# Where the first unit's bfloat16 weights in scratch come from: thirteen groups out of the weight buffers, or eight

### Which function is being tuned?

```python
def hybrid_layer(x, ...):
    h = rms_norm(x, pre_w)
    proj = h @ w_in                       # 2048 x 6016
    za, zb, zc, zd, gate = jnp.split(proj, SPLITS, axis=-1)
    ya = rwkv7_mixer(token_shift(za, mu), ...)
    yb = swa_sink_attention(zb, sinks)
    yc = pool_mixer(zc, pool_w, pool_scale)
    yd = spatial_gating(zd, ...)
    y = jnp.concatenate([ya, yb, yc, yd], axis=-1) * jax.nn.silu(gate)
    return x + rms_norm(y @ w_out, post_w)

def reference(x, ...):                    # x: (4, 2048, 2048) float32
    h = x
    for l in range(2):
        h = hybrid_layer(h, pre_norm_w[l], ..., w_in[l], ..., w_out[l])
    return h
```

### What was edited?

The condition `STORED` goes: in unit 0 every group but the O groups is now stored from its buffer to scratch, and every load that reuses a buffer of unit 0 waits for that store. The casts of Q, C, GD, VD and U from float32 leave `LATER`, and their five places leave `CAST_IN`; every other cast stays at its place.

```diff
@@ -534,8 +534,7 @@
     casts = [(0, g) for g, _ in GIN] + [(0, "O%d" % m) for m in range(4)]
     casts += [(1, g) for g in ("X", "A0", "A1", "A2", "A3", "C", "GA", "GB", "GC", "Q", "GD", "VD", "U", "O0", "O1", "O2", "O3")]
 
-    STORED = ("X", "A0", "A1", "A2", "A3", "GA", "GB", "GC")
-    LATER = [(0, "O%d" % m) for m in range(4)] + [(0, g) for g in ("Q", "C", "GD", "VD", "U")] + [lg for lg in casts if lg[0]]
+    LATER = [(0, "O%d" % m) for m in range(4)] + [lg for lg in casts if lg[0]]
     d_cast = {lg: sig("dma_cast%d%s" % lg, 16) for lg in casts}
 
     EMPTIED = {"nt": [v_nrm], "pp": [a_pre, v_pre], "rw": [v_rw], "ru": [a_rw], "rh": [v_rw, a_rw], "gn": [v_gn, a_gn],
@@ -1420,7 +1419,7 @@
         q.e.dma_start(out=w_bf16(*n), in_=w_f32(*n)).then_inc(*d_cast[n].hit("done"))
 
 
-    CAST_IN = [(0, "GD"), (0, "U"), (1, "X"), (1, "A1"), (1, "A3"), (0, "O0"), (0, "O1"), (0, "O2"), (0, "O3")]
+    CAST_IN = [(0, "GD"), (0, "U"), (1, "X"), (1, "A1")]
     CAST_IN += [(1, "GA"), (1, "GC"), (1, "Q"), (1, "C"), (1, "GD"), (3, "X"), (3, "A1"), (3, "A3"), (1, "O1"), (1, "O3"), (3, "GA")]
     CAST_IN += [(3, "GC"), (3, "C"), (3, "VD"), (4, "X"), (4, "A1"), (4, "A3")]
     assert len(CAST_IN) == len(LATER)
@@ -1430,8 +1429,7 @@
 
         if j > 1:
             q.wait_ge(p_ck, WGS[j - 2] + (LASTC[WGS[j - 2]],))
-            if WGS[j - 2][1] in STORED:
-                q.wait_ge(d_cast[0, WGS[j - 2][1]], "done")
+            q.wait_ge(d_cast[0, WGS[j - 2][1]], "done")
         g = WGS[j][1]
         q.e.dma_start(out=wbuf[j % 2][:, 0:16 * width(g)], in_=w_f32(0, g)).then_inc(*d_wf[j % 2].hit(j))
 
@@ -1654,7 +1652,7 @@
     def w_load(q, j):
         u, g = WGS[j]
         q.wait_ge(p_ck, WGS[j - 2] + (LASTC[WGS[j - 2]],))
-        if WGS[j - 2][0] == 0 and WGS[j - 2][1] in STORED:
+        if WGS[j - 2][0] == 0:
             q.wait_ge(d_cast[0, WGS[j - 2][1]], "done")
         q.wait_ge(d_cast[wset(u), g], "done")
         q.e.dma_start(out=wbuf[j % 2][:, 0:16 * width(g)], in_=w_bf16(wset(u), g)).then_inc(*d_w[j % 2].hit(j))
@@ -1721,7 +1719,7 @@
         if (g, c, h) == ("VD", 0, 0):
             q.wait_ge(v_pre, ("end", u, 3))
             e.dma_start(out=sgub[:].rearrange("p g i -> p (g i)"), in_=sgub_d[wset(u):wset(u) + 1, :].partition_broadcast(128)).then_inc(*d_sgub.hit(u))
-        if h and u == 0 and c == 0 and g in STORED:
+        if h and u == 0 and c == 0 and g[0] != "O":
             j = WI[u, g]
             q.wait_ge(d_wf[j % 2], j)
             e.dma_start(out=w_bf16(0, g), in_=wbuf[j % 2][:, 0:16 * width(g)]).then_inc(*d_cast[0, g].hit("done"))
```

### Where does the old version spend its time?

One profiled execution on the slowest core, in us unless ns is written; L12 is line 12 of the kernel. 1 busy time (PEld: TensorE's weight loads), 2 busy tenths in 40 slices (PEclk: granted clock), 3 DMA queues, 4 the chain that ended last, 5 costly groups with the idle time before them and its releaser, 6 DMA issues.

```text
span 2393.7 us, 55811 instructions; the slowest of 8 cores (2363.9 to 2393.7 us)
## 1 busy us (share of the span) xinstructions
PE 1875.0 (78%) x22012; PEld 979.9 (41%) x22012; DVE 1139.0 (48%) x1944; ACT 982.4 (41%) x1669; POOL 457.1 (19%) x753
## 2 busy tenths in 40 slices
PE   1878896278877778877896799698779678789988
PEld 1334442034433334424442355255445455345433
DVE  1254562234425454455563554556544436555453
ACT  3343363122226552352445533534553344543351
POOL 1120221100012220020213310312221221220230
PEclk9989998688989899988997899899989889999999
DMA  7787678988685475866459434352354973362244
GB/s 181 183 191 165 99 120 154 169 154 188 172 231 165 183 168 146 210 166 177 142 138 220 132 131 151 123 187 85 142 181 144 271 240 140 124 223 105 107 158 181
DMA packets 46129, 391.85 MB, mean 164 GB/s; under 512 B 5360, under 2 KB 6000, under 8 KB 21744
## 3 DMA queue, kind: packets, MB, share of 16 engines
q1 hardware_dynamic: 33200, 256.55, 32.2%
q0 software_dynamic: 12672, 131.73, 27.6%
HBM read 424.57 MB, written 97.52 MB: 218 GB/s over the span
## 4 chain that ended last, share of the span: by engine, by line
PE 48%; DMA 15%; ACT 12%; issue 11%; DVE 9%; POOL 2%; another core or an unknown queue 2%; DVEq 0%; SPq 0%; ACTq 0%; POOLq 0%
PE dense L705 23%; PE dense L700 10%; PE solve L728 7%; DMA sb_wbuf<-wsc_three 3%; PE comm L728 3%; PE dense L702 2%; DMA sb_pw<-post_norm_w 2%; DMA sb_xt<-x 2%; DMA sb_xt<-x_scratch_a,sb_rows 1%; DMA sb_wbuf<-w_in_p 1%; DVE sb_PR L1253 1%; ACT L1044 1%; DMA sb_rows<-row_tables 1%; DVE sb_tp L1228 1%
## 5 line engine op out<-in xcount | busy, mean ns | idle before, releaser
L705 PE MATMUL dense<-sb_hT,sb_wbuf 128*128 128x512 bf16 (+3 forms) x4608 | 1049.6, 381 | 181.2 <-DVE sb_yT L1206 41.1
L705 PEld LDWEIGHTS dense<-sb_hT,sb_wbuf 128*128 128x128 bf16 x4608 | 444.8, 104 | 643.0 <-issue 301.6
L700 PE MATMUL dense<-sb_wbuf,sb_yT 128*128 128x512 bf16 x1408 | 344.1, 395 | 68.8 <-DMA sb_wbuf<-wsc_out 47.0
L700 PEld LDWEIGHTS dense<-sb_wbuf,sb_yT 128*128 128x128 bf16 x1408 | 131.8, 100 | 227.1 <-issue 94.6
L1265 DVE TENSOR_TENSOR sb_TT<-solve,sb_TT 128x512 bf16<-128x512 f32 x160 | 109.9, 687 | 140.4 <-PE solve L728 140.2
L1253 DVE TENSOR_TENSOR sb_PR<-solve,sb_cb 128x512 bf16<-128x512 f32 x256 | 163.7, 682 | 23.4 <-PE solve L728 23.0
L1010 ACT ACTIVATE dense<-dense 128x512 f32<-128x512 f32 x88 | 51.3, 583 | 264.6 <-DVE sb_hT L1212 264.6
L1587 POOL TENSOR_TENSOR sb_Hf<-sb_hs,sb_sC 128x256 f32<-128x256 f32 x64 | 44.3, 693 | 560.3 <-DVE sb_hs L1281 560.3
L728 PE MATMUL solve<-sb_PR 64*64 64x64 bf16 x4608 | 106.4, 195 | 50.6 <-issue 35.0
L1055 ACT CAST sb_PR<-solve 128x512 bf16<-128x512 f32 x128 | 75.3, 588 | 168.1 <-PE solve L728 167.9
L1202 DVE SCALAR_TENSOR_TENSOR sb_rk<-dense,sb_pcol,sb_shb 128x512 f32<-128x512 f32 (+1 forms) x60 | 41.8, 697 | 207.6 <-ACT sb_shb L979 203.7
(11 more groups left out here) (210 smaller groups left out, 2950.2 us busy)
## 6 DMA issues: line engine op xcount, KB each, us to landing
sb_wbuf<-wsc_four SPq DMA_DIRECT2D x33, 2048.0 KB, 10.4
sb_wbuf<-wsc_three SPq DMA_DIRECT2D x35, 1536.0 KB, 8.3
sb_wbuf<-wsc_out SPq DMA_DIRECT2D x20, 2048.0 KB, 9.3
wsc_four<-w_in_p POOLq DMA_DIRECT2D x13, 2048.0 KB, 21.3
sb_wbuf<-w_in_p POOLq DMA_DIRECT2D x8, 2048.0 KB, 18.9
wsc_out<-w_out_p POOLq DMA_DIRECT2D x8, 2048.0 KB, 29.2
sb_xt<-x SPq DMA_DIRECT2D x9, 1024.0 KB, 8.4
sb_wbuf<-w_in_p POOLq DMA_DIRECT2D x5, 1536.0 KB, 13.6
```

Of the source, the lines that this page charges most:

```text
L700: mm = e.matmul(P[:, :], lhsT=yT[:, k, c * 128:(c + 1) * 128], rhs=wt[:, k, :], start=s_, stop=t_)
L705: mm = e.matmul(P[:, 0:m], lhsT=wt[:, k, c * 128:(c + 1) * 128], rhs=hh[:, k, tn - m:tn], start=s_, stop=t_)
```

### What were the times without the change?

| | before |
|---|---|
| time, median of 3 runs | 2399.47 us (2395.32 to 2408.57) |
| the profiled execution's own time | 2395.23 us |
| span of the profile (slowest core; all cores) | 2393.7 us (2363.9 to 2393.7) |
| busy PE, DVE, ACT, POOL | 78%, 48%, 41%, 19% |
| chain that ended last: PE, DMA, ACT, issue, DVE | 48%, 15%, 12%, 11%, 9% |
| DMA time of the SyncE queue, of the GpSimd queue | 32.2%, 27.6% of 16 engines' span |
| a load of 2 MB from scratch, median to landing | 10.4 us |
| a cast of 2 MB (w_in) to scratch, median to landing | 21.3 us |
| the three stores of 2 MB from `wbuf`, median to landing | 24.0 us |
| casts to scratch issued at: O0, O1, O2, O3 | 275.4, 332.9, 348.1, 390.4 us |
| casts to scratch issued at: Q, C, GD and VD, U | 424.7, 446.0, 502.3, 566.9 us |

### Did it help?

Faster: a run takes 1.5% less time than it did.

| | before | after |
|---|---|---|
| time, median (runs) | 2404.02 us (4; 2395.32 to 2436.96) | 2366.48 us (4; 2361.11 to 2369.86) |
| ratio after to before, 95% interval | | 0.9853, 0.9826 to 0.9881 |
| the profiled execution's own time; span of its slowest core | 2395.23; 2393.7 us | 2363.48; 2361.5 us |

The change makes the kernel 1.5% faster, about 35 us (0.0147 x 2401). The prediction was 2374 us, with a range from 2354 to 2399.

The account below looks back on a forecast made before the run. The prediction took TensorE to be bound by weight transfers where the change acts. From 2399 us it took off 29 and 6 for the casts and added 10 for the stores: 2374 us, range 2354 to 2399.

Parts of the forecast that it names:

- The wait for O0 shrinks from 41 to about 12 us: In 420-480 us, the wait for the first output-projection weights would shrink from 41 to about 12 us: 29 us saved.
- The other three casts: Casts issued at 502 to 567 us, beside the loads of the next O groups; removing them may give 6 us more.
- The stores cost 10 us: Five 2 MB stores on the weight-load queue; loads of unit 1's first groups meet those of VD and U: 10 us charged.
- The slower way: Stores delay loads of GD, VD, U, next X and A0 some 8 us each, ending near 2425 us; slower chance 0.08.
- the hole: In 420-480 us PE works only 14 us, DMA 0.99 busy: one 41.3 us wait for the first output-projection weights.
- The sum: Whole kernel: 2399 us, minus 29 and 6 for the removed casts, plus 10 for the added stores, gives 2374 us.

### Why the prediction came out as it did

The main cause: five casts of weights from HBM to HBM ran beside the loads that TensorE and VectorE were waiting for. With the casts alone taken out (no stores in their place) the kernel took 0.9779 of its time, 53 us less (by the interval, 31 to 75). Between the issue of the load of O0, the first group of the output projection's weights, and that of GA, the first input group of unit 1, the next unit, behind the O groups, a core then needed 92.6 us in place of 145.5. The stores that replace the casts cost 23 us when added alone (ratio 1.0097). The two leave some 30 us, where 35 were measured, and the interval of the first is wide enough for that. Times of issue and waits are medians of the eight cores where no core is named. Point by point:

**The wait for O0 shrinks from 41 to about 12 us, 29 saved.** The number is right: it fell from 38.7 to 12.2 us, 26.5 saved. With only Q and C stored it was 16.9 us, so it is mostly these two casts, the ones issued beside the load, that had held it. That it stopped near 12 is luck, as far as is known. The prediction left those 12 us to what stays, the casts of the O groups and the copy of x; they stay too when U alone is still cast, and there six cores did not wait for an O load at all, the two others 5.0 and 8.3 us. What the last 12 us of the change hang on is not shown. On core 7 the loads of O groups issued in 410 to 500 us, two before (O0 and O1) and four after the change, landed so, before and after:

```profile
DMA to landing us min/median/max: 56.8/60.3/63.8
```

```profile
DMA to landing us min/median/max: 8.9/16.0/27.5
```

The load of O0 landed in 27.5 us in place of 63.8, that of O1 in 22.4 in place of 56.8. The Trainium skill, "DMA: Bandwidth & Descriptors", section "Queues, rings and completion order", says that a DMA engine takes turns between the queues that have work for it, a packet at a time. The trace agrees as far as it goes: loads and casts are on different queues, and in 400 to 500 us before the change both were served, in 44.9% and 47.5% of the engines' time; that they change places at every packet is not to be seen in it.

**The other three casts may give 6 us more.** This step failed, in size: the term measured about 26 us at the load of GA. From the O0 load to the GA load 52.1 us were saved, and the wait for O0 is 26.5 of them; with GD, VD and U still cast, and Q and C stored, the stretch was 118.9 us, with all five stored 93.4. It is GD and VD that count there, as U's cast is issued 2 us before the load of GA; what U's cast costs behind it is not shown. The prediction gave no row for its 6 us; TensorE's waits for O loads name 5.7 us more behind O0 (47.0 in all on core 7). What stood there was a wait on VectorE for a 256 KB load of post-norm weights, which the outputs of the O groups need: on core 0 59.0 us before, of which 45.9 beside the wait for O0, 13.1 with Q and C stored, none after. On the median core the 25.5 us between 118.9 and 93.4 are thus some 14 us of this wait (13.9 to 0) and 5 of the waits for O loads (16.9 to 12.2), by an estimate that adds waits of two engines; the other 7 are not explained. TensorE's own list before names VectorE and ScalarE there (10.6 us for `sb_Wb`, 6.3 us for L1010 on core 0), not the load; but the chain of waits before had it, on core 7:

```profile
505.20 45.07 DMA sb_pw<-post_norm_w
```

**The stores cost 10 us.** The mechanism was half right, the size too small: 16.6 us at the issue of O0. The prediction named the stores of VD and U; it is nearly all U. With U cast as before and the other four stored, the load of O0 goes out at 412.3 us, as early as in the kernel before (412.6), though by the mean of the cores 3 us later. On core 7 after the change the five stores, to `wsc_four` in 200 to 360 us, landed so, and the chain runs through the last:

```profile
DMA to landing us min/median/max: 7.2/12.4/30.2
```

```profile
325.62 30.17 DMA wsc_four<-sb_wbuf
...
355.91 24.40 DMA sb_wbuf<-wsc_three
```

The store of U is issued 0.4 us behind unit 1's load of X on the same queue, and a cast of an O group is issued a microsecond later; the store lands after 30.2 us, and only then may the load of A0 reuse the buffer. Then A0 takes 24.4 us more. From one group's load to the next lie 26 to 34 us before U on this core, which hides stores of 7 to 23 us; U's own work took 16 us in the kernel before (331.4 to 347.4 us, from the load of X, sent when VD is done, to that of A0, sent when U is done), and its store meets the load of X and two casts.

**The slower way, stores that hold the loads of GD, VD and the GpSimd queue while the hole stays.** It did not come: with all five stored the load of U goes out at 305.7 us (305.3 before) and that of unit 1's X 5 us later than before; only A0, behind the store of U, is 25 us late. And the hole shrank, as said.

**The sum, 2399 - 29 - 6 + 10.** With the three terms as measured it is -26.5 - 25.6 + 16.6 = -35.5 us, which is how much earlier GA is loaded. Two errors of opposite sign, 20 and 7 us, partly cancelled, so the 2366 us came closer to the forecast than its terms did: that part is luck.

What stays open: with the casts gone, or with U alone still cast, GA is loaded 57 us earlier than before, but the runs end only some 45 us earlier (means of 2356.2 and 2357.4 us, against 2401.3). The median core of these two traces ends 48 to 50 us earlier, so most of the other 12 us is lost between there and the end; to what is not shown.

### What carries over to other kernels?

A copy of weights that is already on the chip in the wanted type was cheaper to store from its buffer than to cast again from HBM, where the buffer had time to spare. Check that time for each buffer by itself: here one store of five, with less work to hide it and other traffic beside it, gave back a third of what was won (16.6 of 52 us). When background DMA is moved, look at what every engine waits for in that stretch, small loads too, and not at the weight loads of TensorE alone.

### What did the runs show of the hardware?

In the stretch where the casts met the loads, a cast weighed about twice a plain transfer of the same bytes written. Before the change, in 400 to 500 us, the software queue moved 5.77 MB in 47.5 us of 16 engines, 8.2 us per MB; it carried only casts there. The hardware queue in the same stretch:

```profile
q1 hardware_dynamic: 810, 10.49, 44.9%
```

That is 4.3 us per MB, the copy of x from HBM to HBM included. Over the whole span before it was 5.0 and 3.0 us per MB (27.6% of 2393.7 us for 131.73 MB, casting loads included, and 32.2% for 256.55 MB). Small loads were held up with the large: over the whole span before, the 24 loads of 256 KB of post-norm weights on core 7 landed in

```profile
DMA to landing us min/median/max: 3.3/8.8/73.9
```

and after the change, on the same core, at worst in 31.4 us.
